# Two neighbouring rows of the expert weights in each partition of a mixture-of-experts block

### What is the reference?

```python
def moe_ffn(h, w_router, b_router, w_gate_up, b_gate_up, w_down, b_down):
    logits = hf @ w_router + b_router                    # hf: 256 x 1024, 32 experts
    top_val, top_idx = lax.top_k(logits, TOP_K)          # TOP_K = 4
    gate = jax.nn.softmax(top_val, axis=-1)
...
    def step(acc, blk):                                  # the tokens of one expert
        tok, g, e = blk
        xb = h_pad[tok]
        gu = xb @ w_gate_up[e] + b_gate_up[e]            # 1024 x 2048 per expert
        glu = jnp.minimum(gu[:, :D_EXPERT], SWIGLU_LIMIT)
        lin = jnp.clip(gu[:, D_EXPERT:], -SWIGLU_LIMIT, SWIGLU_LIMIT)
        act = glu * jax.nn.sigmoid(SWIGLU_ALPHA * glu) * (lin + 1.0)
        y = act @ w_down[e] + b_down[e]                  # 1024 x 1024 per expert
        return acc.at[tok].add(y * g[:, None]), None
```

### Which lines change?

Each gate load now covers 256 rows: partition p takes the rows 2p and 2p+1 of the 256, one run of 16 KB, into two ring slots that lie side by side. There are 4 such loads of 2 MB per expert, with one semaphore per pair of slots. Each waits until both slots have been used, and TensorE waits once for each pair. A down load still has 1 MB in 256 rows, and partition p takes two neighbouring rows, one run of 8 KB. So that the features meet their weights, the gathering matmul and the transposes of the activation take every second column (a stride of 2) of 256, and the gains of the second norm are loaded once more in that order (4 KB). The first gate loads, which wait for the staging area, wait for the second half of a block where they waited for each half before.

```diff
     NDOWN = KD // 2
+    NGATE = KD // 2
...
+        pair_gain = sb("pair_gain", [P, KD])
...
-        SLOT = ((4, 5, 6, 7, 8, 9, 10, 11), (0, 12, 1, 13, 2, 14, 3, 15))
+        SLOT = ((4, 5, 6, 7, 8, 9, 10, 11), (0, 1, 12, 13, 2, 3, 14, 15))

...
+            with nc.allow_non_contiguous_dma(reason="one gain per partition and chunk, 4 KB in all"):
+                sp.dma_start(pair_gain[:].rearrange("p (c j) -> p c j", j=2),
+                             norm2_g[0].rearrange("(c p j) -> p c j", p=P, j=2)).then_inc(s_g2, 16)

...
+            def gate_to(half, c):
+                s = SLOT[half][2 * c]
+                return gate_ring[:, s:s + 2, :].rearrange("p j n -> p (j n)"), s_gl[s // 2]
+
             def load_gate(e, half, c):
-                s = SLOT[half][c]
-                sp.dma_start(gate_ring[:, s, :], w_gate_up[0, e, c * P:(c + 1) * P, :]).then_inc(s_gl[s], 16)
+                dst, done = gate_to(half, c)
+                sp.dma_start(dst, w_gate_up[0, e, 2 * c * P:2 * (c + 1) * P, :].rearrange("(p j) n -> p (j n)", j=2)) \
+                  .then_inc(done, 16)
 
             def load_gate_at(e, half, c):
-                s = SLOT[half][c]
-                sp.dma_start(gate_ring[:, s, :],
-                             w_gate_up[0, bass.ds(e, 1), c * P:(c + 1) * P, :].rearrange("a p n -> (a p) n")) \
-                  .then_inc(s_gl[s], 16)
+                dst, done = gate_to(half, c)
+                sp.dma_start(dst, w_gate_up[0, bass.ds(e, 1), 2 * c * P:2 * (c + 1) * P, :]
+                             .rearrange("a (p j) n -> p (a j n)", j=2)).then_inc(done, 16)
+
+            def down_to(c):
+                return down_ring[:, c].rearrange("p j n -> p (j n)")
 
             def load_down(e, c):
-                sp.dma_start(down_ring[:, c], w_down[0, e, 2 * c * P:2 * (c + 1) * P, :]
-                             .rearrange("(k p) n -> p k n", p=P)).then_inc(s_dl[c], 16)
+                sp.dma_start(down_to(c), w_down[0, e, 2 * c * P:2 * (c + 1) * P, :]
+                             .rearrange("(p j) n -> p (j n)", j=2)).then_inc(s_dl[c], 16)
 
             def down_src(e, c):
                 return w_down[0, bass.ds(e, 1), 2 * c * P:2 * (c + 1) * P, :] \
-                    .rearrange("a (k p) n -> p (a k) n", p=P)
-
-
-            for c in range(KD):
-                if c < 6:
-                    sp.wait_ge(*used(7 + c // 2, c % 2))
+                    .rearrange("a (p j) n -> p (a j n)", j=2)
+
+            for c in range(NGATE):
+                if c < 3:
+                    sp.wait_ge(*used(7 + c, 1))
                 load_gate(0, 0, c)
-            for c in range(KD):
+            for c in range(NGATE):
                 if c % 2 == 0:
-                    sp.wait_ge(*used(10 + c // 4, c // 2 % 2))
+                    sp.wait_ge(*used(10 + c // 2, 1))
                 load_gate(1, 1, c)
...
-                    for c in range(KD):
-
-                        sp.wait_ge(s_gu, (i - 1) * (2 * KD) + (half * KD + c + 1))
+                    for c in range(NGATE):
+
+                        sp.wait_ge(s_gu, (i - 1) * (2 * KD) + (half * KD + 2 * c + 2))
                         load_gate_at(e, half, c)
                     for c in range(NDOWN):
 
                         sp.wait_ge(s_du, i * (2 * NDOWN) + ((half - 1) * NDOWN + c + 1))
-                        sp.dma_start(down_ring[:, c], down_src(e, c)).then_inc(s_dl[c], 16)
+                        sp.dma_start(down_to(c), down_src(e, c)).then_inc(s_dl[c], 16)
...
-                g = cols[:, ROW_G2 + 4 * r:ROW_G2 + 4 * r + 4].unsqueeze(2).to_broadcast([P, 4, P])
+                g = pair_gain[:, 4 * r:4 * r + 4].unsqueeze(2).to_broadcast([P, 4, P])

...
+            dve.wait_ge(s_g2, 16)
             evacuate_gather(0)
...
                 for k in range(4 * r, 4 * r + 4):
                     for t in range(T):
                         for part in range(3):
+                            lo = part * D + k // 2 * 2 * P
                             last = mm(o[:, (k % 4) * P:(k % 4 + 1) * P],
-                                      parts[:, t, part * D + k * P:part * D + (k + 1) * P], place_bf[:, t, :],
+                                      parts[:, t, lo + k % 2:lo + 2 * P:2], place_bf[:, t, :],
                                       k == 4 * r and t == 0 and part == 0)
                 last.then_inc(s_gps, 1)
...
                     for k in range(KD):
                         s = SLOT[half][k]
-                        pe.wait_ge(s_gl[s], 16 * i + 16)
+                        if k % 2 == 0:
+                            pe.wait_ge(s_gl[s // 2], 16 * i + 16)
                         for b, m in ((glu_b, 0), (lin_b, 1)):
                             for c in range(2):
                                 lo = m * D + c * FH
...
                     for c in range(FH // P):
-                        last = nc.tensor.transpose(t_b[:, c * P:(c + 1) * P], lin[:, c * P:(c + 1) * P], ident[:])
+                        lo = c // 2 * 2 * P
+                        last = nc.tensor.transpose(t_b[:, c * P:(c + 1) * P], lin[:, lo + c % 2:lo + 2 * P:2], ident[:])
                     last.then_inc(s_aps, 1)
                     if half == 0:
                         pe.wait_ge(s_pt, i + 1)
```

More of the change, by code:

```diff
@@ L222, in hybrid_block_kernel @@
         s_sela, s_selb = sem("selector_a_ready"), sem("selector_b_ready")
-        s_gl = [sem(f"gate_loaded{i}") for i in range(NSLOT)]
+        s_gl = [sem(f"gate_loaded{i}") for i in range(NSLOT // 2)]
+        s_g2 = sem("pair_gains_loaded")
         s_dl = [sem(f"down_loaded{i}") for i in range(NDOWN)]
@@ L369, in _ @@
                         sp.wait_ge(s_du, (i - 1) * (2 * NDOWN) + (half * NDOWN + c + 1))
-                        sp.dma_start(down_ring[:, c], down_src(2 * i + half - 1, c)).then_inc(s_dl[c], 16)
+                        sp.dma_start(down_to(c), down_src(2 * i + half - 1, c)).then_inc(s_dl[c], 16)
             for c in range(NDOWN):
```

### What did one profiled run look like?

One profiled execution on the slowest core, in us unless ns is written; L12 is line 12 of the kernel. 1 busy time (PEld: TensorE's weight loads), 2 busy tenths in 40 slices (PEclk: granted clock), 3 DMA queues, 4 the chain that ended last, 5 costly groups with the idle time before them and its releaser, 6 DMA issues.

```text
span 1132.6 us, 14659 instructions
## 1 busy us (share of the span) xinstructions
PE 1026.0 (91%) x5749; PEld 479.0 (42%) x5749; DVE 278.0 (25%) x516; ACT 187.8 (17%) x252; POOL 22.2 (2%) x36
## 2 busy tenths in 40 slices
PE   6999997999999888999989898888888988888897
PEld 6989995333333232333333333232323232233332
DVE  5655886211111111111111111111111010111112
ACT  5477433011101010101010101000010100010101
POOL 3200002000000000000000000000000000000000
PEclk9999998999999999999999999999999999999999
DMA  9933578899999999999999999999999999999996
GB/s 315 322 121 126 186 291 340 327 418 419 417 417 417 418 418 413 417 419 418 418 419 418 417 417 418 417 418 418 417 417 418 417 419 418 418 419 419 418 417 247
DMA packets 97330, 431.01 MB, mean 381 GB/s; under 512 B 7884, under 2 KB 28896, under 8 KB 64512
## 3 DMA queue, kind: packets, MB, share of 16 engines
q1 hardware_dynamic: 97304, 430.76, 94.7%
q10 hardware_dynamic: 8, 0.00, 0.0%
HBM read 429.68 MB, written 1.05 MB: 380 GB/s over the span
## 4 chain that ended last, share of the span: by engine, by line
PE 39%; DMA 27%; SPq 24%; DVE 6%; issue 3%; ACT 0%; POOL 0%; ACTq 0%; DVEq 0%; POOLq 0%
PE bank L973 38%; DMA gate_ring<-in_w_gate_up_dram 22%; SPq L329 11%; SPq L386 9%; DMA down_ring<-in_w_down_dram 4%; SPq L370 3%; DVE area_x L954 1%; PE bank L1238 1%; DVE area_m L626 1%; DVE area_x L938 1%; DVE area_x L626 1%; DVE area_x L939 1%; SPq L378 0%; DMA area_x<-in_x_dram 0%; DVE down_ring L626 0%
## 5 line engine op out<-in xcount | busy, mean ns | idle before, releaser
L973 PE MATMUL bank<-gate_ring,area_m 128*64 128x512 f32 x2048 | 466.3, 597 | 49.1 <-DMA gate_ring<-in_w_gate_up_dram 49.1
L973 PEld LDWEIGHTS bank<-gate_ring,area_m 128*64 128x64 f32 x2048 | 140.0, 136 | 357.1 <-issue 206.9
L973 PE MATMUL bank<-down_ring,area_x 128*64 128x512 f32 x1024 | 230.5, 600 | 24.3 <-DVE area_x L954 13.7
L938 DVE TENSOR_SCALAR area_x<-bank 128x512 f32<-128x512 f32 x32 | 22.1, 692 | 743.2 <-PE bank L973 743.2
L973 PEld LDWEIGHTS bank<-down_ring,area_x 128*64 128x64 f32 x1024 | 72.3, 137 | 163.8 <-issue 142.4
L973 PE MATMUL bank<-area_m 128*128 128x128 bf16 (+4 forms) x1024 | 121.9, 277 | 1.3 <-ACT area_m L609 1.3
L601 ACT ACTIVATE area_x<-area_x 128x512 f32<-128x512 f32 x32 | 20.2, 630 | 489.9 <-DVE area_x L938 489.9
L973 PEld LDWEIGHTS bank<-area_m 128*128 128x128 bf16 (+3 forms) x1024 | 77.5, 114 | 55.9 <-issue 52.1
L609 ACT ACTIVATE area_m<-bank 64x512 f32<-64x512 f32 x64 | 37.8, 591 | 311.4 <-PE bank L973 311.0
L973 PE MATMUL bank<-w_hi,act_in 128*128 128x256 f32 x320 | 59.9, 288 | 1.5 <-DVE act_in L662 1.5
L973 PE MATMUL bank<-act_in,w_hi 128*128 128x256 f32 x320 | 58.4, 284 | 0.0
(11 more groups left out here) (171 smaller groups left out, 477.0 us busy)
## 6 DMA issues: line engine op xcount, KB each, us to landing
gate_ring<-in_w_gate_up_dram SPq DMA_DIRECT2D x256, 1024.0 KB, 20.1
down_ring<-in_w_down_dram SPq DMA_DIRECT2D x128, 1024.0 KB, 23.4
raw<-in_w_in_dram SPq DMA_DIRECT2D x16, 1024.0 KB, 10.2
raw<-in_w_out_dram SPq DMA_DIRECT2D x4, 1024.0 KB, 5.1
raw<-in_w_pool_up_dram SPq DMA_DIRECT2D x2, 1024.0 KB, 11.6
raw<-in_w_attn_up_dram SPq DMA_DIRECT2D x2, 1024.0 KB, 4.9
area_x<-in_x_dram SPq DMA_DIRECT2D x2, 512.0 KB, 3.8
out_dram<-gate_ring SPq DMA_DIRECT2D x4, 256.0 KB, 2.1
```

Of the source, the lines that this page charges most:

```text
L938: nc.vector.tensor_scalar(glu, glu_b[:], LIMIT, None, ALU.min).then_inc(s_glu, 1)
L973: return nc.tensor.matmul(o, lhsT, rhs, start=start, stop=True, skip_group_check=True)
```

### How long did it take before?

| | before |
|---|---|
| median time of 3 runs | 1133.45 us (1132.58 to 1134.44) |
| span of the profiled execution | 1132.6 us |
| TensorE matmul busy | 1026.0 us (91%) |
| VectorE, ScalarE busy | 278.0 us (25%), 187.8 us (17%) |
| DMA packets, bytes | 97330, 431.01 MB |
| DMA mean rate | 381 GB/s |
| gate loads | 256 of 1024.0 KB, median 20.1 us from issue to landing |
| down loads | 128 of 1024.0 KB, median 23.4 us from issue to landing |
| chain that ended last | TensorE 39%, DMA 27%, SyncE's queue 24%, VectorE 6% |

### What happened to the run time?

Faster: a run takes 1.3% less time than it did.

| | before | after |
|---|---|---|
| median of 4 runs each, same chip | 1133.95 us (1132.58 to 1135.28) | 1119.78 us (1118.15 to 1121.56) |
| ratio of after to before | | 0.9871, 95% interval 0.9854 to 0.9887 |
| span of the profiled execution (its time) | 1132.6 us | 1116.3 us (1118.15 us) |

The kernel became 14.2 us faster; 1117 us was forecast, with a range of 1110 to 1129.

The account below looks back on a forecast made before the run. The DMA engines were taken to set the pace between 204 and 1118 us. About -19.5 us for the stream and two delays of +1.8 us summed to -16 us, giving 1117 us, range 1110 to 1129.

Parts of the forecast that it names:

- The cost of a run: In the weight stream, about 10 ns per run belong to no byte; 16 KB runs were estimated at 428 GB/s.
- The rival: Weight stream: two rate levels belong to tensors or their addresses, not run length; about 1137 us; chance of slower 0.10.
- The two delays: One chunk more of TensorE work before DMA restarts near 204 us and after the last gate load: +1.8 us each.
- the coarser steps: Between the stream's start and end, weights arriving two chunks at a time cost nothing; the queue holds an expert or so ahead.
- The strided operands: Stride-2 operands of gather and transposes fit TensorE's spare time unless costing over an extra microsecond per expert.
- the gain per expert: Weight stream: gate loads 19.90 to 19.58 us, down loads 10.28 to 9.95; 0.65 us for each of some 30 experts.

### Why was the prediction right?

**The main cause.** From 204 us to the end of the weights the DMA engines are the limit, and they pay for each contiguous run as well as for its bytes. The change halves the runs of the weights. The 378 MB that are loaded in the loop, for 30 experts, stream in 889.6 us instead of 907.8, from the issue of the first of these loads (the first reload) to the landing of the last gate load; the kernel went from 1133.95 to 1119.78 us. With the gate runs alone put back to 8 KB (loads still 2 MB) the stream took 898.4 us and the kernel 1129.3; with the down runs alone put back to 4 KB it took 898.6 us and the kernel 1127.8; with both put back 907.4 us and the kernel 1137.2. The two gains, 8.9 and 9.1 us, add up to the whole. Each of them saves 960 runs per engine (30 experts x 512 runs / 16 engines), that is 9.2 and 9.5 ns per run. The packet records of the six traces show the same without any subtraction of kernels: between 300 and 1050 us a run of 4 KB took 163.4 ns of an engine on average, one of 8 KB 313.6 to 314.2, one of 16 KB 614.8 to 615.1. So two runs took some 13 ns more than one of twice the length; the stream shows a little less, as the records overlap (DMA share 1.02 before, 1.01 after).

**The cost of a run was read rightly from two rates.** The forecast took 408 GB/s as the rate of 4 KB runs and 421.5 as that of 8 KB runs, got 10 ns per run from them, and extrapolated 428 GB/s to 16 KB runs. Measured were 9.2 to 9.5 ns, and 428 to 432 GB/s in two stretches of 18 us in which gate weights stream in 16 KB runs. The 426 GB/s of the whole stream, a third of it down weights at 421.5, fit 428. By the two rates of the forecast a run without end would reach an estimated 16 x 4096 B / 150.4 ns = 436 GB/s. The Trainium skill, page "DMA: Bandwidth & Descriptors", section "Where 436 GB/s comes from", gives 435 GB/s as the ceiling of the ports into the memory on the chip; no run here has runs long enough to show it, but the rates bend toward it. The same section has loads from HBM bound by about 358 GB/s for each core; here, with one core running, 426 GB/s were measured, so that bound did not hold.

**The rival, that the levels belong to the tensors or addresses, is refuted.** Before, the rate was 408 GB/s while down weights streamed and 422 while gate weights did; had that been a matter of the tensors, only the delays below would have been left of the change. With 8 KB runs for both tensors both streamed at 421 to 423 GB/s. With two neighbouring rows read from DRAM as in the change, but written to two places 16 KB apart on the chip, the gain of the down loads was gone: 898.6 us of stream instead of 889.6.

**Larger loads gave nothing.** The Trainium skill, page "DMA: Bandwidth & Descriptors", advises 1 MiB or more per DMA for full bandwidth (section "Rules for kernel authors"). Here the step from 1 to 2 MB with the runs unchanged left the rate at 418 GB/s, and the kernel took 1137.2 us beside 1135.6 before: 1 MB was large enough.

**The two delays came as forecast.** Slots come free and weights arrive two chunks of 128 features at a time, which costs one chunk of matmuls at either end of the stream: the first reload was issued 4.25 us after the first gate matmul instead of 2.54 (+1.7, forecast 1.8), and after the last gate load 16 matmuls followed in 3.68 us instead of 8 in 1.96, with +1.9 us to the end (forecast 1.8). In between the coarser steps cost nothing, because the queue held loads all the time (DMA share 1.01).

**The strided operands cost nothing that shows in the time.** The forecast had them in TensorE's spare time. The gathering matmuls kept their mean of 219 ns with a stride of 2 in the operand that is loaded as weights; the transposes went from 276 to 292 ns, 2 us over all 128, beside 44.9 us that TensorE spends waiting for gate weights.

**The size was off by a little.** Forecast were -19.5 us for the stream and -16 in all; measured were -18.25 and -14.2. The term that was too large is the gain per expert, 0.65 us, read from rates of stretches of 9 and 21 us; the profiles show 18.25 / 30 = 0.61. The remaining half microsecond lies within the scatter of the times: the first 192 matmuls of the dense part alone vary by 1.7 us between profiles (23.29 to 25.02).

### What carries over to other kernels?

Where DMA share stays at 1.0, look at the rate in stretches that move different tensors: two levels with different run lengths give the cost of a run, and from it what a longer run is worth before anything is built. That the levels belong to the run lengths has to be tested, as here by giving both tensors the same runs. A run must be unbroken on both sides, so the layout on the chip has to put neighbouring rows side by side; here the order of the features was mended at no visible cost in matmuls and transposes that were there anyway. Joining loads as well as runs has a price at the ends of the stream, one chunk of work at each, and from 1 to 2 MB with the same runs it gained nothing.

### What did the runs show that was not expected?

SyncE's issues became short. In the trace between 240 and 1080 us an issue of gate weights held SyncE for a median of 997 ns before and one of down weights, in the later loop, for 1987 ns; after the change both took 333 ns. Here are the rows of the trace by tile (least, median and greatest ns; first and last start), before and after:

```profile
L329 SPq DMA_DIRECT2D gate_ring<-in_w_gate_up_dram x220: 332/997/4096, 241.1 to 1078.1; - x110
...
L386 SPq DMA_DIRECT2D down_ring<-in_w_down_dram x84: 373/1987/5636, 471.1 to 1068.1; - x84
```

```profile
L340 SPq DMA_DIRECT2D gate_ring<-in_w_gate_up_dram x112: 332/333/3990, 255.5 to 1052.2; - x112
...
L398 SPq DMA_DIRECT2D down_ring<-in_w_down_dram x88: 332/333/333, 466.1 to 1079.0; - x88
```

With both runs put back and the loads still of 2 MB a gate issue took a median of 2139 ns, with the gate runs alone put back 3647, with the down runs alone 917. These medians do not follow the number of runs per expert (1024 in the changed kernel, 1536 with one kind put back, 2048 with both put back and in the kernel before). They fit an issue that is held while many runs are waiting. Take as the backlog of an issue the runs of weight loads, its own included, that the packets of its trace show as not yet moved. Of the issues between 240 and 1080 us in the six traces, 596 began with a backlog under 1150, and none of them took over 600 ns; 405 began with 1400 or more, and 404 of them did. The issues of over 600 ns ended when 1159 to 1403 runs were left (medians of the six profiles). What sets that number was not tested. The stream did not depend on it, since the queue never ran empty (DMA share 1.01 to 1.02). It fits that SyncE's queue held 24% of the chain before and holds 2% now: those were issues held behind a backlog, and the DMA behind them was at its limit all the time.
